# A two-layer decoder step: slot order of the layers, a third gate buffer, input weights in 256-column pieces

**Profile.** The page is one execution under the profiler, slowest core; times in us unless marked ns, Lnnn a source line. Parts: engine busy times, 40 slices in busy tenths (PEclk is TensorE's granted clock), DMA queues, the critical chain, the costliest instruction groups (busy, mean ns, idle before and its releaser), DMA issues.

```text
span 530.8 us, 8350 instructions; the slowest of 8 cores (522.1 to 530.8 us)
## 1 busy us (share of the span) xinstructions
PE 423.5 (80%) x2312; PEld 198.0 (37%) x2312; DVE 392.1 (74%) x485; ACT 307.3 (58%) x471; POOL 256.4 (48%) x313
## 2 busy tenths in 40 slices
PE   1242868679888888778879889999979999999991
PEld 1111323233333333333334436444434446444440
DVE  1711498999999999789997875686775777677575
ACT  5002798989998888678984523335471542443332
POOL 4001388886877776775567732142332642223131
PEclk9995897979999999979998989999998999999997
DMA  7999723997956232333313442542233222322075
GB/s 219 170 150 203 206 87 80 197 173 146 148 187 192 87 114 85 119 119 114 107 59 113 134 140 92 152 160 81 79 121 118 69 95 91 90 96 81 40 244 217
DMA packets 28787, 68.71 MB, mean 129 GB/s; under 512 B 2403, under 2 KB 13667, under 8 KB 28726
## 3 DMA queue, kind: packets, MB, share of 16 engines
q1 hardware_dynamic: 17270, 55.07, 31.2%
q0 software_dynamic: 11472, 13.11, 17.0%
HBM read 63.64 MB, written 18.36 MB: 154 GB/s over the span
## 4 chain that ended last, share of the span: by engine, by line
PE 39%; DVE 18%; issue 15%; ACT 11%; DMA 9%; POOL 6%; DVEq 1%; ACTq 0%; POOLq 0%; SPq 0%
PE PG L296 13%; PE PA L296 8%; PE PO L463 7%; DMA W_in<-a_w_in 6%; DVE WK L738 4%; POOL HG L1074 3%; DVE WK L796 3%; DVE WK L728 3%; DMA XN<-x_p 3%; PE PR L321 3%; DVE WK L764 2%; PE PO L274 2%; ACT XS L510 2%; ACT WK L547 2%; PE PG L373 2%
## 5 line engine op out<-in xcount | busy, mean ns | idle before, releaser
L296 PE MATMUL PA<-UT,W_in 128*128 128x512 bf16 x512 | 121.4, 392 | 12.1 <-DMA W_in<-a_w_in 12.1
L296 PE MATMUL PG<-UT,W_in 128*128 128x512 bf16 x512 | 125.6, 396 | 6.3 <-DVE WK L892 2.3
L463 PE MATMUL PO<-W_out,HG 128*128 128x512 bf16 x464 | 104.9, 379 | 4.1 <-POOL HG L1074 3.3
L738 DVE SCALAR_TENSOR_TENSOR WK<-PA,VT,WK 128x511 f32<-128x511 f32 (+2 forms) x96 | 71.8, 748 | 25.9 <-ACT WK L528 18.9
L537 ACT ACTIVATE WK<-PG 128x1024 f32<-128x1024 f32 x32 | 32.7, 1023 | 97.8 <-PE PG L296 92.4
L296 PEld LDWEIGHTS PG<-UT,W_in 128*128 128x128 bf16 x512 | 51.3, 101 | 73.6 <-issue 19.1
L296 PEld LDWEIGHTS PA<-UT,W_in 128*128 128x128 bf16 x512 | 50.4, 101 | 70.5 <-issue 20.0
L722 DVE TENSOR_TENSOR UT<-PO,VT 128x1024 bf16<-128x1024 bf16 x30 | 36.4, 1215 | 41.4 <-PE PO L274 41.0
L463 PEld LDWEIGHTS PO<-W_out,HG 128*128 128x128 bf16 x464 | 44.2, 98 | 58.4 <-issue 8.3
L1106 POOL COPY ST<-EXT 128x15 f32<-128x15 f32 x32 | 11.8, 372 | 110.2 <-ACT EXT L579 110.2
L274 PE MATMUL PO<-IDENTB,XS 128*128 128x128 bf16 x232 | 19.6, 233 | 37.1 <-POOL XS L1090 26.9
(11 more groups left out here) (172 smaller groups left out, 630.9 us busy)
## 6 DMA issues: line engine op xcount, KB each, us to landing
XR<-x_p SPq DMA_DIRECT2D x34, 512.0 KB, 4.7
XN<-x_p SPq DMA_DIRECT2D x30, 512.0 KB, 4.4
x_p<-XR SPq DMA_DIRECT2D x16, 512.0 KB, 3.0
y_p<-XR SPq DMA_DIRECT2D x16, 512.0 KB, 2.9
W_in<-a_w_in POOLq DMA_DIRECT2D x4, 1024.0 KB, 33.5
W_in<-b_w_in POOLq DMA_DIRECT2D x4, 1024.0 KB, 14.3
W_out<-a_w_out POOLq DMA_DIRECT2D x2, 1024.0 KB, 51.5
W_out<-b_w_out POOLq DMA_DIRECT2D x2, 1024.0 KB, 13.5
```

The lines of the kernel that those rows point to most:

```text
L296: last = e.matmul((PG if half else PA)[:, ci, :], lhsT=W_in[l][:, k, m * 128:(m + 1) * 128], rhs=ut[:, k, :], start=(k == 0), stop=(k == N ...
L463: last = e.matmul(bank[:, half, :], lhsT=hg[:, k, s * 128:(s + 1) * 128], rhs=W_out[l][:, k, half * 512:(half + 1) * 512], start=(k == 0), ...
L738: e.scalar_tensor_tensor(out=xc, in0=PA[:, ci, 0:T - d], scalar=vcol(c, V_CW0 + k), in1=xc, op0=ALU.mult, op1=ALU.add).then_inc(dve_conv, 1)
```

**Old kernel.**

- time, median of 3 runs: 529.75 us (529.46 to 532.94)
- span of the profiled execution, slowest core: 530.8 us (cores 522.1 to 530.8)
- TensorE (PE) busy: 423.5 us, 80%
- VectorE (DVE) busy: 392.1 us, 74%
- ScalarE (ACT) busy: 307.3 us, 58%
- GpSimd (POOL) busy: 256.4 us, 48%
- chain that ended last, by engine: PE 39%, DVE 18%, issue 15%, ACT 11%, DMA 9%, POOL 6%

**Task.**

```python
# layer 0 (recurrent), per prompt and per sample group
u = rmsnorm(x, g);  xb, gate = split(u @ w_in)            # 1024 -> 2048
xc = causal_conv4(xb) + b                                 # history of 3 rows is a state
r, i = sigmoid(xc_blocks @ w_r + b_r), sigmoid(xc_blocks @ w_i + b_i)   # 8 blocks of 128
a = exp(-8 * r * softplus(-lam))
b = sqrt(1 - a*a) * i * xc                                # the root is 1 at position 0
h[t] = a[t] * h[t-1] + b[t]                               # over the 2048 rows
x1 = x + (h * silu(gate)) @ w_out
# layer 1 (pooling)
u = rmsnorm(x1, g);  xb, gate = split(u @ w_in)
pooled = windowed_mean(xb, w in (2, 4, 8, 16), by 256 channels) - xb
z = (pooled @ w_grp + b_grp) * scale
y = rmsnorm(x1 + (z * silu(gate)) @ w_out, final_norm)
# returns y, the last rows of xb (3 and 15), and the last h, for both groups
```

**Modification.**

- The slots are given by a table: ten of layer 0, then six times one of layer 1 and one of layer 0, then ten of layer 1. Tables also say in which slot each row tile is normalised and transposed, and in which each output projection runs; there are two places for them in a slot.
- HG has three buffers, UT a third one laid over working memory that the recurrence used for its second buffer set (from pair 10 on, the recurrence has one set). XN has one buffer of its own, with the third HG buffer as a second one for the first 16 row tiles; XR has three buffers.
- The pieces of `w_in` are 256 columns wide, eight for each layer, and slot q of a layer (q below 4) waits for the two pieces it reads. Those of layer 1 are issued in slots 4 to 7, its `w_out` in slots 9 and 11.
- The load of row tile 4 no longer waits for a weight piece, and its transposes stand at the end of slot 0. Squares write their unused output into the gate buffer, and not into XS.
- In pairs of layer 0 that a layer-1 slot follows, a squared is computed on ScalarE.
- The sample group's first normalisation is in slots 1 and 2; the rest runs in slots 23 to 31, and its last output projection and two transposes to rows in the tail.

```diff
+S32 = 32
+
+
+def slot_tables():
+    pair_at = [(0, q) for q in range(10)]
+    for i in range(6):
+        pair_at += [(1, i), (0, 10 + i)]
+    pair_at += [(1, q) for q in range(6, 16)]
+    at = [[0] * NP, [0] * NP]
+    for s, (l, q) in enumerate(pair_at):
+        at[l][q] = s
+    return pair_at, at
+
+
+PAIR_AT, AT = slot_tables()
+
+OUT_TILES = ((0, 0), (0, 1), (0, 2), (1, 0), (0, 3), (1, 1), (1, 2), (1, 3))
+OUT_OF = [(l, 4 * t + r) for l, t in OUT_TILES for r in range(4)]
+OUT_IX = {x: o for o, x in enumerate(OUT_OF)}
+OUT_SLOT = [5, 5, 6, 7, 9, 11, 13, 14, 15, 16, 17, 18, 19, 20, 21, 22, 23, 23, 24, 25, 26, 27, 28, 28, 29, 30, 31, 32, 32, 32, 32, 32]
+OUTS = [[o for o in range(NB) if OUT_SLOT[o] == s] for s in range(S32 + 1)]
+FIN_IX = {o: OUT_OF[o][1] for o in range(NB) if OUT_OF[o][0]}
+
+NORM_OF = [(0, b) for b in range(12)] + [(1, b) for b in range(4)] + [(0, b) for b in range(12, 16)] + [(1, b) for b in range(4, 16)]
+NORM_IX = {x: n for n, x in enumerate(NORM_OF)}
+T_AT = {4: (0, 1), 5: (1, 1), 6: (2, 1), 7: (3, 0), 8: (3, 1), 9: (4, 1), 10: (5, 1), 11: (6, 1), 12: (7, 1), 13: (8, 0), 14: (8, 1),
+        15: (9, 1), 16: (11, 0), 17: (11, 1), 18: (12, 1), 19: (13, 1), 20: (14, 1), 21: (15, 1), 22: (16, 1), 23: (17, 1),
...
+def xn_of(n):
+    return n % 2 if n < 16 else 0
+
...
+def pair_set(q):
+    return q % 2 if q < 10 else 0
...
+def a2_on_act(q):
+    return PAIR_AT[AT[0][q] + 1][0] == 1
...
-        UT = [sb("UT%d" % i, [128, NCH, T], BF16) for i in range(2)]
-        HG = [sb("HG%d" % i, [128, NCH, T], BF16) for i in range(2)]
-        XN = [sb("XN%d" % i, [128, D], F32) for i in range(2)]
-        XR = [sb("XR%d" % i, [128, D], F32) for i in range(4)]
+        WK = sb("WK", [128, 8208], F32)
+        UTA = [sb("UT%d" % i, [128, NCH, T], BF16) for i in range(2)]
+        HGA = [sb("HG%d" % i, [128, NCH, T], BF16) for i in range(3)]
+        XNA = sb("XN", [128, D], F32)
+        XR = [sb("XR%d" % i, [128, D], F32) for i in range(3)]
         XS = sb("XS", [128, D], BF16)
         FN = sb("FN", [128, D], F32)
-        WK = sb("WK", [128, 8208], F32)
...
+        UT = [UTA[0][:], UTA[1][:], WK[:, 1024:3072].bitcast(BF16).rearrange("p (k t) -> p k t", t=T)]
+        HG = [h[:] for h in HGA]
+        XN = [XNA[:, :], rows_of(HGA[2], 0)]
+        IOTI = TMP16[:, 0, :].bitcast(I32)
...
+            for s in range(S32):
+                l = PAIR_AT[s][0]
+                inproj(s, 0, 0)
+                inproj(s, 1, 0)
+                sample(s)
+                for o in OUTS[s][:1]:
+                    out(o)
+                sample_late(s)
+                inproj(s, 0, 1)
+                for n in TMID[s]:
+                    transposes(n)
+                if l == 0:
+                    lru_gates(s, 0)
+                inproj(s, 1, 1)
+                for o in OUTS[s][1:]:
+                    out(o)
+                if l == 0:
+                    lru_gates(s, 1)
+                else:
+                    grouped(s)
+                for n in TEND[s]:
+                    transposes(n)
+            out(27)
+            out(28)
...
-            def w_in_dma(l, j, half):
+            def w_in_dma(l, p, half):
                 w = (a_w_in, b_w_in)[l]
-                c0 = half * D + j * 512
-                e.dma_start(out=W_in[l][:, :, c0:c0 + 512],
-                            in_=w.rearrange("(kc p) n -> p kc n", p=128)[:, :, c0:c0 + 512]).then_inc(ld_win[l][2 * j + half], 16)
+                c0 = half * D + p * 256
+                e.dma_start(out=W_in[l][:, :, c0:c0 + 256],
+                            in_=w.rearrange("(kc p) n -> p kc n", p=128)[:, :, c0:c0 + 256]).then_inc(ld_win[l][2 * p + half], 16)
 
...
+            def weights(s):
+                if s == 4:
+                    e.wait_ge(pe_s, PS["rows0"])
+                    w_in_dma(1, 0, 0)
+                    w_in_dma(1, 0, 1)
+                    e.dma_start(out=W_grp[:], in_=b_w_grp.rearrange("g (kc p) j -> p (g kc) j", p=128)).then_inc(ld_wgrp, 16)
+                elif s in (5, 6, 7):
+                    w_in_dma(1, s - 4, 0)
+                    w_in_dma(1, s - 4, 1)
+                elif s == 9:
+                    w_out_dma(1, 0)
+                elif s == 11:
+                    w_out_dma(1, 1)
 
             e.memset(IDENT[:], 0.0).then_inc(pool_id, 1)
...
-            def load_xn(b):
-                if b >= NP:
-                    o = b - NP
-                    e.wait_ge(st_xr[o % 4], 16 * (o // 4 + 1))
-                if b == 4:
-                    e.wait_ge(ld_win[0][1], 16)
-                if b < 6:
-                    e.wait_ge(dve_xs, b - 3)
-                else:
-                    e.wait_ge(pool_xs, b - 5)
-                e.dma_start(out=XN[b % 2][:], in_=rows(x_p if b < NP else x1_p, b % NP)).then_inc(ld_xn[b % 2], 16)
+            def stored(o):
+                e.wait_ge(st_xr[o % 3], 16 * (o // 3 + 1))
+
+            def load_xn(n):
+                l, b = NORM_OF[n]
+                if l:
+                    stored(OUT_IX[0, b])
+                p = XN_PREV[n]
+                if n == 4:
+                    e.wait_ge(dve_xs, 1)
+                elif n == 5:
+                    e.wait_ge(dve_xs, 2)
+                else:
+                    e.wait_ge(pool_xs, p - 3)
+                e.dma_start(out=XN[xn_of(n)], in_=rows(x1_p if l else x_p, b)).then_inc(ld_xn[xn_of(n)], 16)
 
             def load_xr(o):
-                if o < 2:
-                    e.wait_ge(dve_xs, 3 + o)
-                elif o < 4:
-                    e.wait_ge(pool_w, 2)
-                else:
-                    e.wait_ge(st_xr[o % 4], 16 * (o // 4))
-                e.dma_start(out=XR[o % 4][:], in_=rows(x_p if o < NP else x1_p, o % NP)).then_inc(ld_xr[o % 4], 16)
+                l, b = OUT_OF[o]
+                if o == 0:
+                    e.wait_ge(dve_xs, 4)
+                elif o >= 3:
+                    stored(o - 3)
...
-            w_in_dma(0, 0, 0)
-            w_in_dma(0, 0, 1)
-            w_in_dma(0, 1, 0)
-            w_in_dma(0, 1, 1)
+            for p in range(4):
+                w_in_dma(0, p, 0)
+                w_in_dma(0, p, 1)
...
-            for t in range(2 * NP):
-                inproj(t, 0, 0)
-                inproj(t, 1, 0)
-                if t == 0:
-                    transposes(4)
-                sample(t)
-                if t >= LAG:
-                    out(t - LAG)
-                inproj(t, 0, 1)
-                if t < NP:
-                    lru_gates(t, 0)
-                    inproj(t, 1, 1)
-                    lru_gates(t, 1)
-                else:
-                    inproj(t, 1, 1)
-                    grouped(t)
-                for b in blocks(t)[-1:]:
-                    transposes(b)
-            for o in range(2 * NP - LAG, NB - 1):
-                out(o)
-            sample(2 * NP)
-            out(NB - 1)
...
+            def square(s, n):
+                if n < 4:
+                    src, junk = XN0[n], XS0[n]
+                    e.wait_ge(ld_xn0[n], 16)
+                else:
+                    src, junk = XN[xn_of(n)], SGJ[s % 2]
+                    e.wait_ge(ld_xn[xn_of(n)], 16 * XN_USE[n])
+                    if n < 8:
+                        e.wait_ge(dve_xs, n - 3)
+                    else:
+                        e.wait_ge(pool_xs, n - 7)
+                    gate_free(s)
+                    e.wait_ge(act_sq, n)
+                e.activation(out=junk, in_=src, func=AF.Square, accum_out=SS[:, n % 4:n % 4 + 1]).then_inc(act_sq, 1)
```

More of the change, by code:

```diff
@@ new lines @@
+NORM_SLOT = {n: T_AT[n][0] for n in T_AT}
+NORM_SLOT[16] = 10
+NORMS = [[n for n in range(4, NB) if NORM_SLOT[n] == s] for s in range(S32 + 1)]
+TMID = [[n for n in range(4, NB) if T_AT[n] == (s, 0)] for s in range(S32 + 1)]
+TEND = [[n for n in range(4, NB) if T_AT[n] == (s, 1)] for s in range(S32 + 1)]
+UT_OF = {(0, 0): 0, (0, 1): 1, (0, 2): 0, (1, 0): 1, (0, 3): 2, (1, 1): 0, (1, 2): 1, (1, 3): 2}
+HG_OF = {(0, 0): 0, (0, 1): 1, (0, 2): 0, (1, 0): 2, (0, 3): 1, (1, 1): 0, (1, 2): 1, (1, 3): 0}
@@ new lines, with before_in, prev_pair, rstd_on_act @@
+UT_ORDER = ((0, 0), (0, 1), (0, 2), (1, 0), (0, 3), (1, 1), (1, 2), (1, 3))
+HG_ORDER = OUT_TILES
+def before_in(order, homes, tile):
+    same = [x for x in order[:order.index(tile)] if homes[x] == homes[tile]]
+    return same[-1] if same else None
+def prev_pair(s):
+    return PAIR_AT[s - 1] if s else (None, None)
+def rstd_on_act(n):
+    s = NORM_SLOT.get(n, 0)
+    return s == 0 or PAIR_AT[s - 1][0] == 0
+ACT_RS = {}
+POOL_RS = {}
+for _n in range(NB):
+    if rstd_on_act(_n) and (_n < 4 or NORM_SLOT[_n] < S32):
+        ACT_RS[_n] = 2 * len(ACT_RS) + 2
+    else:
+        POOL_RS[_n] = 2 * len(POOL_RS) + 2
@@ new lines, in xn_of, with set_prev @@
+def xn_of(n):
+    return n % 2 if n < 16 else 0
+XN_USE = {n: sum(1 for m in range(4, n + 1) if xn_of(m) == xn_of(n)) for n in range(4, NB)}
```

(230 more changed lines are left out.)

1057 lines of the change are left out of this document (485 added, 572 removed).

**Outcome.** Change in run time: +5.8%.

The changed kernel takes 561.7 us where the kernel before takes 529.75: the ratio is 1.0585 (95% interval 1.0546 to 1.0624), 32 us slower. In some runs of this study the cores of one group ran at a lower granted clock than the others; such runs are left out of every comparison, and where a trace was taken in one, a core outside that group is read.

What follows compares the result with a forecast made beforehand. It took layer 0 as limited by VectorE (142.3 of 160 us), layer 1 by TensorE (190.1 of 200), and the start by full DMA engines. 529.75 - 14 (start) - 11 (overlap) + 3 (given back) = 508 us, range 495 to 522.

Steps and rivals of the forecast that it cites:

- The alternation of the layers: Six layer-0 slots alternating with layer-1 slots, in which VectorE has room: 17 us at most, counted as 11 us saved.
- I counted 3 us for it: Last slots and tail: packed sample group, one sample projection in the tail and waits from fewer row buffers give back 3 us.
- The start: First slot: gate projection near 32 us instead of 51.28, 19 us earlier; 14 us counted as DMA is full there.
- The half rate of the weight queue: Slots 2 to 5: packets half as long halve the queue's rate, slots wait for weights, the start gains nothing; part of 537 us.
- the other side: Whole kernel slower, 537 us, by late weights and a single normalisation buffer; slower by over 1% had chance 0.06.
- idle time taken for room: Layer-0 slots: TensorE idle 2.8 us a slot, times six alternating slots, 17 us at most, of which 11 us counted.
- a single normalisation buffer: Alternating slots: the one buffer stalls them instead of filling them; part of the slower case of 537 us.

**Why the prediction was wrong.**

**The main cause.** The alternation of the layers was forecast to save 11 us and costs 23: with it undone, and the rest of the change kept, the kernel took 538.6 us against 561.7. Of these 23 us, 13 (8 to 19 by the interval) hang on one shared buffer. Layer 1's scaled product lies in the buffer into which a recurrence slot writes its tanh, so in alternating slots the tanh waits for the other layer's gate product, which stands in VectorE's list behind two convolutions and a residual; ScalarE waited 32.4 us for it in five slots, and TensorE 11.8 us for the tanh. With a buffer of its own for that product the kernel took 548.0 and 549.3 us. Own buffers for the window sums and the transposed input and both recurrence sets besides brought 543.5 us; which of these counts was not tried. The last 5 us to the serial order are left. Some 3 of them lie in slots 0 to 9, ahead of the alternation, and slots 10 to 31 take 329.7 us against 328.7: with memory for it the alternation costs about nothing there, but it saves nothing either. TensorE has single waits there for the residual, the transposed input and the pooled rows (5.8, 5.1 and 3.5 us); their cause was not separated further.

**The second cause.** All that the change does beside the alternation and the new start (half-width pieces, and the load of row tile 4 not held) costs 19 us: the changed kernel with the alternation undone takes 538.6 us, the kernel before with nothing but the new start 519.5. I counted 3 us for it. By place and by waits most of it is the sample group's, but its places alone were not put back in any run, nor was the fourth row buffer. Its steps were spread over slots 17 to 31 and now stand in slots 2 and 23 to 31; there TensorE reaches them before VectorE is done with their input and waits 7.5, 6.8 and 3.9 us at three of them (with the alternation undone), against 2.7 us at most before. By the times at which each slot's SiLU starts, slots 22 to 31 take 24 us more than with the new start alone, while slots 10 to 21, free of sample work, take 11.5 us less. In slots 1 to 9 the loss is 9 us; the sample group left out of the changed kernel makes that stretch 6 us shorter, so the larger part is its first normalisation in slots 1 and 2.

**The start: right in kind, and 4 us too large.** The prediction took 19 us for the first gate projection, with input weights in pieces of half the width and the load of row tile 4 not held, and counted 14 us for the whole. In the kernel before with nothing but the new start, the first slot's SiLU came 15 us earlier (median of the cores) and the kernel took 519.5 us, 10 us less. The half rate of the weight queue that the prediction named as the way to the other side did not come: 201 GB/s in the first 60 us (184 in the changed kernel) against 191. The packets of the weights did take more engine time for the same bytes, 105 us of the 16 engines against 90.

**The step that failed: idle time taken for room.** The prediction multiplied the idle time of TensorE in a layer-0 slot (2.8 us) by six, to 17 us at most, and counted 11 of them as filled by the other layer's work. The idle time was there: in slots 10 to 15 of the kernel before, the six layer-0 slots that now alternate, TensorE was busy 73.8 of 89.8 us. The waits that were to shrink shrank too: those for the bf16 cast and the scaled rows fell from 16.3 us in slots 10 to 21 to 2.1. But others took their place, 11.8 us for the tanh (3.1 before), 5.1 for the residual, 5.1 for the transposed input and 3.5 for the pooled rows. The step presumes that the work of the two layers is independent inside a slot. It is not: each engine works off one list, two layers that take turns share working memory which in serial order was never in use by both, and the change took one of two recurrence sets away in just those slots. The new wait stands in the changed kernel (the tanh waits for `dve_hg`, VectorE's gate product, when the slot before was layer 1), and the prediction did not follow it through VectorE's list. Without the sample group in either kernel, slots 10 to 21 took 167.0 us before and 183.0 after, though two output projections (about 3.5 us each) had left them: the loss there is the prompt's own.

**The other side, seen by other causes.** The prediction named a slower end of 537 us, by weights that come late and by a single normalisation buffer. Neither happened, and 561.7 us is slower still: no wait for weights beyond the first piece showed, and ScalarE's waits for rows to normalise in the alternating slots were 0.7 us. The slower end came from the two things that were given 3 us and minus 11.

**The sum.** 529.75 us of the kernel before, minus 10 for the start (519.5), plus 19 for the sample group's places and the rest (538.6), plus 23 for the alternation, is the measured 561.7. It must come out so, as each term is the step from one measured kernel to the next; in another order the terms could be others. The sample group shows this: it weighs 34 us in the kernel before and 43 in the changed one, 9 more and not 19. That without it the alternation's delays are no longer hidden behind its waits would explain the difference, but no run shows it.

**What to carry to other kernels.**

Before two stages are run side by side to fill an idle engine, list the buffers that they share and, for each, the instruction that frees it and what stands ahead of that one in its engine's list; here one wait of a tanh for the other layer's product cost 13 us. Work that is a chain across engines can be dearer when it is packed: the sample group took 34 us of the time when it was spread over slots 17 to 31, and 43 us in slots 1, 2 and 23 to 31. When a change has parts, time the cheap part alone: the new start by itself made the kernel 2% faster (ratio 0.9793, 0.9727 to 0.986).

**What the runs showed of the hardware that was not expected.**

A wait of TensorE can cost more than its own length. The same matmuls were busy 434.1 us in the changed kernel and 423.5 in the one before, at mean granted clocks of 0.919 to 0.928 and 0.945 to 0.951, and 428.0 us with the alternation undone (the trace of the changed kernel lacks 41 of its 2312 matmuls, so its figure is rather too low). Around one wait of 3.49 us for the pooled rows, the timeline of TensorE in the changed kernel, and then the granted clock of the stretches there (the column behind POOL's):

```profile
211.08 3.62 PE L432 MATMUL PA<-UT,W_in 128*128 128x512 bf16 x16
214.75 3.40 PE L432 MATMUL PG<-UT,W_in 128*128 128x512 bf16 x15
221.64 1.86 PE L464 MATMUL PR<-XCB,W_grp 128*128 128x512 bf16 x4 [3.49 <-DVE XCB L990]
224.06 1.01 PE L407 MATMUL PO<-IDENTB,XS 128*128 128x128 bf16 x8 [0.56 <-POOL XS L1278]
224.86 4.76 PE L432 MATMUL PA<-UT,W_in 128*128 128x512 bf16 x16
229.46 3.62 PE L593 MATMUL PO<-W_out,HG 128*128 128x512 bf16 x15
```

```profile
211.00:216.00 5.00, 4.95 (x27) 2.34 (x26) 2.45 (x2) 4.97 (x8) 0.00 (x0) 1.00 1.08 260
216.00:222.00 6.00, 2.51 (x11) 0.92 (x10) 4.89 (x9) 5.62 (x10) 1.42 (x3) 0.86 1.03 160
222.00:226.00 4.00, 3.44 (x15) 1.57 (x14) 3.75 (x4) 1.83 (x3) 2.89 (x3) 0.50 0.32 71
226.00:230.00 4.00, 4.00 (x17) 1.72 (x16) 1.46 (x2) 2.81 (x5) 2.34 (x1) 0.85 0.57 222
230.00:236.00 6.00, 5.95 (x29) 2.71 (x28) 5.50 (x11) 1.21 (x3) 2.78 (x5) 1.00 0.00 0
```

TensorE was busy before the wait at the higher level (1.00, 2.4 GHz); after it the granted clock is 0.50, the lower level (1.2 GHz), and then comes back. The sixteen matmuls that begin in the slow stretch take 4.76 us, where the sixteen ahead of the wait took 3.62. With no gaps, in slots 22 to 31 of the kernel before without the sample group, the granted clock stayed at 1.00 for 115 us. So TensorE was busy some 10 us longer with the same matmuls, where the two profiled spans are 29 us apart. How much of the 10 reached the time of the kernel no run separates; what did is part of the prices above.
